# Router logits from rows that are not yet normalised, and a last output tile computed strip by strip

## What was changed

The residual sum `pre` is turned and multiplied with router weights scaled by the LayerNorm gain; mean, deviation and LayerNorm bias enter the 40 logits afterwards (`folded`, made once from the column sums of the scaled weights). Group and expert logits become one vector of 40 with eight places for the groups. VectorE centres `h`, ScalarE scales it and GpSimd adds the bias. Router and counting products take other places between TensorE's steps, and tile 4 is computed first in strip 0 over all steps, then in strip 1. The order of ScalarE's work behind the last tile changes too.

```diff
-            sp.dma_start(w_router[:, :, 4:36], d["w_router"][0].rearrange("(k p) n -> p k n", p=P)).then_inc(small_in, 16)
+            sp.dma_start(w_router[:, :, ROUTED_AT:ROUTED], d["w_router"][0].rearrange("(k p) n -> p k n", p=P)).then_inc(small_in, 16)
+            for x, name in enumerate(("ln1_g", "ln1_b")):
+                sp.dma_start(ln_rows[KT * x:KT * (x + 1), :], d[name].rearrange("o (k p) -> (o k) p", p=P)).then_inc(small_in, 16)
...
             def out_rows(b):
-                wait(pe, taken, b - 1)
+                wait(pe, pre_ready, 2 * (b - 1))
+                rows = slice(P * b, P * (b + 1))
                 for k in range(KT):
-                    if k == 6 and b > 0:
-                        turn_h(b - 1)
+                    if b == 0 and k == 6:
+                        turn_ln()
+                    if b == 1 and k == 2:
+                        fold()
+                    if b > 1 and k == 1:
+                        prefix(b - 2)
+                    if b > 0 and k == 3:
+                        turn(b - 1, 0)
+                        turn(b - 1, 1)
+                    if b > 0 and k == 6:
+                        router(b - 1, 0)
+                        router(b - 1, 1)
...
+            def out_rows_by_strip(b):
+                wait(pe, pre_ready, 2 * (b - 1))
+                rows = slice(P * b, P * (b + 1))
+                for x in range(2):
+                    out, cols = bank[b % 2][x][:], slice(512 * x, 512 * (x + 1))
+                    for k in range(KT):
+                        if x == 0 and k == 1:
+                            prefix(b - 2)
+                        if x == 0 and k == 3:
+                            turn(b - 1, 0)
+                            turn(b - 1, 1)
+                        if x == 0 and k == 6:
+                            router(b - 1, 0)
+                            router(b - 1, 1)
+                        if x == 1 and k == 5:
+                            prefix(b - 1)
+                        if x == 1 and k == 6:
+                            turn(b, 0)
+                        pe.matmul(out, m_hi[:, k, rows], w_hi[:, k, cols], start=(k == 0), stop=False)
+                        pe.matmul(out, m_lo[:, k, rows], w_hi[:, k, cols], start=False, stop=False)
+                        last = pe.matmul(out, m_hi[:, k, rows], w_lo[:, k, cols], start=False, stop=(k == KT - 1))
+                    last.then_inc(strip_done, 1)
+            def turn_ln():
+                pe.wait_ge(small_in, SMALL)
+                pe.transpose(ln_columns, ln_rows[:], ident[0:2 * KT, 0:2 * KT]).then_inc(ln_turned, 1)
+            def fold():
+                pe.wait_ge(fold_ready, 1)
+                pe.matmul(bank_c[:, 0:2 * ROUTED], ones[:], fold_in[:].rearrange("p x n -> p (x n)"), start=True, stop=True).then_inc(fold_done, 1)
...
-            for b in range(TB):
+            for b in range(TB - 1):
                 out_rows(b)
-                if b > 0:
-                    router(b - 1)
-                if b == 0:
-                    pe.wait_ge(consts_done, 1)
-                if b > 1:
-                    prefix(b - 2)
-            pe.wait_ge(taken, TB - 1)
+            out_rows_by_strip(TB - 1)
+            router(TB - 1, 0)
             table(0)
             table(1)
-            keep_busy(9)
-            turn_h(TB - 1)
-            router(TB - 1)
-            keep_busy(5)
-            prefix(TB - 2)
+            keep_busy(1)
+            turn(TB - 1, 1)
+            keep_busy(2)
+            router(TB - 1, 1)
             table(2)
-            keep_busy(6)
+            table(3)
+            keep_busy(11)
             prefix(TB - 1)
             keep_busy(4)
-            table(TB - 2)
             table(TB - 1)
-            keep_busy(22)
+            keep_busy(19)
...
+            for b in range(TB - 1):
+                take_root(b)
+                take_turned(b, 0)
+                take_turned(b, 1)
+                rescale(b)
+            take_turned(TB - 1, 0)
+            act.wait_ge(strip_done, 2 * TB)
+            act.wait_ge(keep["up_in"][0], 16)
+            split_up(0)
+            take_turned(TB - 1, 1)
+            take_root(TB - 1)
+            rescale(TB - 1)
+            split_up(1)
             split_up(2)
             split_up(3)
...
+            def add_bias(b):
+                for x, cols in enumerate(halves):
+                    g.wait_ge(rescaled, 2 * b + x + 1)
+                    g.tensor_tensor(h[:, b, cols], h[:, b, cols], ln_b[:, cols], ALU.add).then_inc(h_ready, 1)
...
+            def fold():
+                v.memset(b_router[:, GROUPS:ROUTED_AT], MASKED)
+                v.memset(w_scaled[:], 0.0)
+                v.memset(weighted_bias, 0.0)
+                v.drain()
+                v.wait_ge(ln_turned, 1)
+                for cols in (slice(0, GROUPS), slice(ROUTED_AT, ROUTED)):
+                    shape = (P, KT, cols.stop - cols.start)
+                    for x, to in enumerate((w_scaled[:], weighted_bias)):
+                        v.tensor_tensor(to[:, :, cols], w_router[:, :, cols], ln_columns[:, KT * x:KT * (x + 1)].rearrange("p (k a) -> p k a", a=1).to_broadcast(shape), ALU.mult)
+                v.drain()
+                v.tensor_reduce(fold_in[:, 0, :], w_scaled[:].rearrange("p k n -> p n k"), AX.X, ALU.add)
+                v.tensor_reduce(fold_in[:, 1, :], weighted_bias.rearrange("p k n -> p n k"), AX.X, ALU.add)
+                v.drain()
+                v.sem_inc(fold_ready, 1)
...
             def pick(b):
                 v.wait_ge(logits_done, b + 1)
-                v.tensor_tensor(group8[:, 0:GROUPS], tile_logits(b)[:, 0:GROUPS], b_router[:, 0:GROUPS], ALU.add)
-                v.tensor_tensor(logits[:], tile_logits(b)[:, GROUPS:GROUPS + EXPERTS], b_router[:, GROUPS:GROUPS + EXPERTS], ALU.add).then_inc(logits_taken, 1)
+                v.scalar_tensor_tensor(raw_logits[:], folded[:, 0, :], mv[:, b, 0:1], tile_logits(b), ALU.mult, ALU.add).then_inc(logits_taken, 1)
+                v.drain()
+                v.scalar_tensor_tensor(logits[:], raw_logits[:], rstd[:, b:b + 1], folded[:, 1, :], ALU.mult, ALU.add)
...
-            norm(0)
-            for b in range(1, TB):
+            fold()
+            norm(0)
+            take_fold()
+            pick(0)
+            for b in range(1, TB - 1):
                 norm(b)
-                if b > 1:
-                    select(b - 2, b - 1)
-                pick(b - 1)
-            pick(TB - 1)
+                select(b - 1, b)
+                pick(b)
+            last = TB - 1
+            v.wait_ge(x_loaded[last % 2], 16 * (last // 2 + 1))
+            add_rows(last, 0)
+            v.drain()
+            count_rows(last, 0)
+            select(last - 1, last)
+            add_rows(last, 1)
+            v.drain()
+            count_rows(last, 1)
+            variance(last)
+            v.drain()
+            center(last, 0)
+            invert(last)
+            center(last, 1)
+            pick(last)
...
-            select(TB - 2, TB)
+            select(TB - 1, TB)
```

More of the change, by code:

```diff
@@ L52 @@
 EXPERTS, PER_GROUP, GROUPS = 32, 8, 4
+ROUTED, ROUTED_AT = 8 + EXPERTS, 8
 DE = 256
@@ L1069, in route @@
         free = keep["ya"][:].rearrange("p k t -> p (k t)")
-        pre, hT = free[:, 0:2 * D].rearrange("p (b n) -> p b n", n=D), free[:, 2 * D:3 * D].rearrange("p (k c) -> p k c", k=KT)
+        pre, preT = free[:, 0:2 * D].rearrange("p (b n) -> p b n", n=D), free[:, 2 * D:3 * D].rearrange("p (k c) -> p k c", k=KT)
         ln_g, ln_b = free[:, 3 * D:4 * D], free[:, 4 * D:5 * D]
[L1072 to L1075, removed]
+        w_router, b_router, ln_rows = sb("w_router_sb", [P, KT, ROUTED]), sb("b_router_sb", [P, ROUTED]), sb("ln_rows", [2 * KT, P])
+        w_scaled = sb("w_scaled", [P, KT, ROUTED])
+        folded, fold_in = sb("folded", [P, 2, ROUTED]), sb("fold_in", [P, 2, ROUTED])
+        stats, mv, root, rstd, eps = sb("stats", [P, 12]), sb("mv", [P, TB, 2]), sb("root1", [P, TB]), sb("rstd", [P, TB]), sb("eps1", [P, 1])
+        raw_logits, logits = sb("raw_logits", [P, ROUTED]), sb("logits", [P, ROUTED])
+        top8, idx8 = sb("top8", [P, 8]), sb("idx8", [P, 8], U32)
         group_f, picks = sb("group_f", [P, 1]), sb("picks", [P, TB, 2])
@@ L1090, in route @@
         bank_table = bank[1][0]
-        tile_logits = lambda b: bank_l[:, 64 * b:64 * b + 36] if b < TB - 1 else bank_h[0][:, 0:36]
+        tile_logits = lambda b: bank_l[:, 64 * b:64 * b + ROUTED] if b < TB - 1 else bank_h[0][:, 0:ROUTED]
+        weighted_bias = place[:].rearrange("p b n c -> p (b n c)")[:, 0:KT * ROUTED].rearrange("p (k n) -> p k n", k=KT)
         w_loaded, rows_in = keep["w_out_in"], keep["rows_in"]
         x_loaded, h_stored = ([sem(f"{n}{x}") for x in range(2)] for n in ("x_loaded", "h_stored"))
-        small_in, split_hi, split_lo, out_done, taken = (sem(n) for n in ("small_in", "split_hi", "split_lo", "out_done", "taken"))
```

(135 more changed lines are left out.)

## The computation

```
h = layer_norm(ALPHA * x + merged @ w_out, ln1_g, ln1_b)
p_group = softmax(h @ w_group + b_group);  p_g, g_idx = top_k(p_group, 1)
logits_e = h @ w_router + b_router         # 32 experts, 8 of the chosen group count
top_vals, top_idx = top_k(logits_e of the group, 2)
weights = p_g * softmax(top_vals)
f = sum over the two experts of weight * ((silu(a) * b) @ w_down),  a, b = split(h @ w_gate_up)
out = layer_norm(ALPHA * h + f, ln2_g, ln2_b)
```

## The kernel as it stood

| | us |
|---|---|
| median of 3 runs | 1180.2 (1179.92 to 1181.32) |
| profiled execution | 1180.05, span 1178.2 |
| TensorE busy | 1151.9 (98% of the span) |
| VectorE busy | 739.4 (63%) |
| ScalarE busy | 596.4 (51%) |
| DMA | 210.64 MB, mean 179 GB/s |

### Its profile

One profiled execution on the slowest core, in us unless ns is written; L12 is line 12 of the kernel. 1 busy time (PEld: TensorE's weight loads), 2 busy tenths in 40 slices (PEclk: granted clock), 3 DMA queues, 4 the chain that ended last, 5 costly groups with the idle time before them and its releaser, 6 DMA issues. The chain is left out here.

```text
span 1178.2 us, 20110 instructions
## 1 busy us (share of the span) xinstructions
PE 1151.9 (98%) x7145; PEld 1021.2 (87%) x7145; DVE 739.4 (63%) x1353; ACT 596.4 (51%) x1007; POOL 87.4 (7%) x91
## 2 busy tenths in 40 slices
PE   8999999999999999999999999899999999999997
PEld 8999999999999999999988999788788888878873
DVE  3326345365454653645555865656899999989955
ACT  3233343434434334343465733313688888888952
POOL 0000000000000000000000000011222222222113
PEclk9999999999999999999999999999999999999999
DMA  6623425315252152531623335722799999999926
GB/s 203 170 78 93 125 66 152 95 51 154 76 151 76 53 151 76 136 98 51 176 73 88 92 112 186 254 96 85 286 367 352 371 352 373 374 362 373 373 81 267
DMA packets 178485, 210.64 MB, mean 179 GB/s; under 512 B 14055, under 2 KB 141544, under 8 KB 178429
## 3 DMA queue, kind: packets, MB, share of 16 engines
q1 hardware_dynamic: 155440, 188.07, 48.3%
q10 hardware_dynamic: 13644, 10.77, 2.9%
q0 software_dynamic: 9344, 11.03, 2.7%
HBM read 200.19 MB, written 32.71 MB: 198 GB/s over the span
## 5 line engine op out<-in xcount | busy, mean ns | idle before, releaser
L349 PE MATMUL bank_u<-x_hi,w_hi 128*128 128x320 f32 (+1 forms) x1024 | 326.6, 319 | 0.4 <-DVE x_lo L788 0.4
L350 PE MATMUL bank_u<-x_lo,w_hi 128*128 128x320 f32 (+1 forms) x1024 | 318.9, 311 | 0.0
L351 PE MATMUL bank_u<-x_hi,w_lo 128*128 128x320 f32 (+1 forms) x1024 | 318.1, 311 | 0.0
L349 PEld LDWEIGHTS bank_u<-x_hi,w_hi 128*128 128x128 f32 x1024 | 192.5, 188 | 8.6 <-issue 7.0
L350 PEld LDWEIGHTS bank_u<-x_lo,w_hi 128*128 128x128 f32 x1024 | 193.0, 188 | 0.0
L351 PEld LDWEIGHTS bank_u<-x_hi,w_lo 128*128 128x128 f32 x1024 | 192.8, 188 | 0.0
L783 DVE TENSOR_TENSOR w_lo<-w_raw,w_hi 128x1024 fp32r<-128x1024 f32 x80 | 97.8, 1222 | 114.6 <-ACT w_hi L554 113.9
L554 ACT CAST w_hi<-w_raw 128x1024 fp32r<-128x1024 f32 x80 | 83.5, 1043 | 42.0 <-issue 28.4
L1552 PE MATMUL banks<-w_hi_space,xT_hi 128*128 128x512 f32 x256 | 102.5, 400 | 0.0
L1554 PE MATMUL banks<-w_hi_space,xT_lo 128*128 128x512 f32 x256 | 99.8, 390 | 0.0
L1553 PE MATMUL banks<-w_lo_space,xT_hi 128*128 128x512 f32 x256 | 99.8, 390 | 0.0
(11 more groups left out here) (302 smaller groups left out, 2184.4 us busy)
## 6 DMA issues: line engine op xcount, KB each, us to landing
w_raw<-in_w_in SPq DMA_DIRECT2D x64, 512.0 KB, 4.2
first_up<-in_w_gate_up SPq DMA_DIRECT2D x16, 2048.0 KB, 12.0
second_up<-in_w_gate_up SPq DMA_DIRECT2D x16, 2048.0 KB, 12.1
first_down<-in_w_down SPq DMA_DIRECT2D x16, 1024.0 KB, 11.1
second_down<-in_w_down SPq DMA_DIRECT2D x16, 1024.0 KB, 11.1
k_cache<-in_cache_k SPq DMA_DIRECT2D x16, 512.0 KB
v_cache<-in_cache_v SPq DMA_DIRECT2D x16, 512.0 KB
w_raw<-in_w_branch SPq DMA_DIRECT2D x16, 512.0 KB, 4.3
```

Source lines behind the costliest of these rows:

```text
L349: pe.matmul(out, w_hi[:, u % 2, k, :], x_hi[:, k, cols], start=(k == 0), stop=False)
L350: pe.matmul(out, w_hi[:, u % 2, k, :], x_lo[:, k, cols], start=False, stop=False)
L351: last = pe.matmul(out, w_lo[:, u % 2, k, :], x_hi[:, k, cols], start=False, stop=(k == KT - 1))
```

## Timing with the edit

The edit cost 0.74% of the run time.

The changed kernel takes 1188.7 us (1187.5 to 1188.8) against 1180.1 us: a ratio of 1.0074 with a 95% interval of 1.0062 to 1.0086, 8.7 us slower. The forecast was 1183.6 us (its sum of 3.3 us on 1180.2 gives 1183.5), 1178.8 to 1188.0: the right direction, and more than half of the loss missed.

A forecast was written before the change was run, and what follows sets the result against it. TensorE was the limit until the output products end, then a serial VectorE chain to the token table, gather and first expert. Terms: 2.8 + 3.5 - 4.0 + 1.0 = 3.3 us slower; predicted 1183.6 us, range 1178.8 to 1188.

The forecast's parts named there:

- TensorE stands about 2.8 us for the small loads: Tile 0, before step 6: the transpose of the LayerNorm rows waits for all small loads, so TensorE idles about 2.8 us.
- About 3.5 us of work moves ahead of the end of the products: Before the products end, TensorE also takes tile 3's router (1.71), two prefixes (0.57 each), half a turn and the fold.
- The chain behind the products gets 4.0 us shorter: From the products' end to the token table: 13.2 us instead of 17.2, with ScalarE's exponential ending 11.8 us after the products.
- Sharing costs the gather about 1 us: At the gather of rows: the second expert's load starts nearer to it, and sharing costs about 1 us, an estimate.

## Looking back

### Why the forecast had the direction and missed the size

The main cause of the 8.7 us is that the first rows' gather now runs into the load of the second expert's weights. With that load moved to the end of the products, and nothing else, the changed kernel took 1183.1 us beside 1179.7 for the kernel before: 5.3 us of the loss are gone. The kernel before, with nothing but that load held back, took 1185.7 us beside 1179.7. The second cause is TensorE's wait for the LayerNorm rows in tile 0: with those rows loaded first and a wait of their own, the changed kernel took 1186.2 us, and 2.1 us are gone.

- **"TensorE stands about 2.8 us for the small loads" held.** The wait was 2.38 us in the trace and 2.1 us in the time. It could be read from the trace before, where the last small load released VectorE at 757.57 us.
- **"About 3.5 us of work moves ahead of the end of the products" was nearly right.** The products ended 7.3 us later. Of that, 2.4 is the wait, and 0.7 is a longer stretch of low clock at the start of tile 0 (granted clock 0.50 instead of 0.66 between 746 and 750 us). The old kernel with only its load delayed also showed 0.50 there and ended its products at 813.7 instead of 812.1 (1.0 of it because the stage began later), so this differs from one execution to the next and is not the change's. The other 4.2 us, by subtraction, are the moved router, prefixes, turn and fold.
- **"The chain behind the products gets 4.0 us shorter" held in size:** 17.2 to 12.8 us, 4.4. Its reason was only half right. ScalarE's exponential did end late, 11.3 us behind the products (11.8 forecast), but VectorE was no sooner: its selection ended 0.2 us after it, partly because GpSimd's bias additions held it up.
- **"Sharing costs the gather about 1 us" is the step that failed.** It cost 5.5 us in the trace and 5.3 us in the time. The forecast saw that the second expert's load starts nearer to the gather, and then put 1 us for it without working it out from any row. In the trace the gather grew from 4.0 to 7.6 us, landing only about when the load's queue emptied. TensorE had 4.6 us of fillers for a wait that was now longer, stood 4.8 us, and came back at a granted clock of 0.50, which stretched the turns and fillers up to the first expert from 4.7 to 6.6 us. So the term was 3.6 + 1.9. The numbers for it were there: the last transfer queued with the load, a broadcast issued at 820.55 us, took 12.8 us to land in the kernel before, so that it ended 14.8 us after the load's start at 818.5. The rows landed at 834.3, 1 us behind that end. Started at 826.6 the same queue ends near 841.4, close to the 840.75 at which the rows came. That the gather waits for the end of the queue is argued from this agreement; the runs show that it is long when the load starts 5 to 7 us ahead of it.
- **The shorter chain itself made this worse.** The load starts when the last rows are normalised, 7.2 us behind the products, much as before (6.4). The token table came 10.8 us after the load's start before and 5.6 us after the change. What was saved between the two had served as time for the load.

By the sum of the parts: 7.3 - 4.4 + 3.6 + 1.9 = 8.4 us at the first expert, of 8.7 in the span; the experts behind it only shift (303.6 us before and 304.1 after, from the first expert's first product to the last expert's last). The three other terms, 2.8 + 3.5 - 4.0 = 2.3 us in the forecast, came to 7.3 - 4.4 = 2.9, so the direction was no luck.

The Trainium skill says in "DMA: Bandwidth & Descriptors", section "Issuing engines are not separate DMA queues", that DMAs started by different engines run on the same 16 DMA engines and interleave. The runs agree: a gather issued by GpSimd took 7.6 us beside a load issued by SyncE, and the first rows came 3.5 us after the issue with the load out of the way.

What stays open is the last 1.8 us with both moves made (1181.5 us beside 1179.7). In the trace of that kernel the first expert starts 1.5 us late: the moved TensorE work outweighs the shorter chain, and about 0.6 us are fillers at a granted clock of 0.50 behind a wait of 2.0 us. But the experts took 2.1 us less in that execution, and it ended 0.7 us ahead of the trace before. So the place of the 1.8 us is not shown, and no run put the moved work back.

### What to carry to other kernels

When a change shortens a chain that ends in a small, urgent transfer, look up which large transfers start before it and when the last of them lands: here a gather behind a 3 MB load took 7.6 us, and 3.5 us with the load out of the way. Issue bulk loads as soon as their buffer is free rather than behind the last step of the chain that they run beside. Size TensorE's filler products for the wait that results (no run here tried that): once it ran dry for 4.8 us, it came back at half clock. A small load that TensorE waits for between its products goes to the head of the queue with a semaphore of its own.

### What the hardware showed that was not expected

Some VectorE operations last until GpSimd's operation beside them is over. Timeline of GpSimd and VectorE in the changed kernel's last tile, behind a line of VectorE from tile 0's pick, where GpSimd was idle:

```profile
772.58 0.26 DVE L1432 SCALAR_TENSOR_TENSOR logits<-raw_logits,rstd,folded 128x40 f32<-128x40 f32 x1
...
823.67 2.54 POOL L1342 TENSOR_TENSOR yc<-yc,ya 128x512 f32<-128x512 f32 x2 [2.44 <-ACT yc L1297]
...
823.96 1.05 DVE L1432 SCALAR_TENSOR_TENSOR logits<-raw_logits,rstd,folded 128x40 f32<-128x40 f32 x1
...
825.49 0.74 DVE L1437 TENSOR_TENSOR shifted<-logits,top 128x4 f32<-128x4 f32 x1
```

The 40-element operation took 1.05 us instead of 0.26 and the 4-element one 0.74; they end at 825.0 and 826.2, where GpSimd's two additions end (1.27 us each). The MAX8 of one input that started between them, at 825.09, took its usual 0.17 us. The Trainium skill describes this in "SBUF — State Buffer", section "SBUF: two separate sides": VectorE, with two inputs from SBUF, and a GpSimd operation that reads SBUF share a port pair, and whichever starts first holds it for its whole instruction. The trace agrees, with 0.8 and 0.6 us lost. Operations with a single tile as input were held up too: two of 128x128 (`place`) took 2.30 us beside the additions of tile 3, and 0.48 us at 795 us, where GpSimd was idle. Without the 1.4 us the token table would have come about 0.2 us sooner, an estimate: VectorE goes on only when ScalarE's exponential is there, and that ended 0.2 us before the selection.

A DMA's issue can wait, too: SyncE stood 5.65 us on issuing a load of 4 KB behind some 3.5 MB of loads and the router's weights in small rows. With the LayerNorm rows moved to the head of the list, SyncE stood 4.31 us on issuing the router's weights instead. A late place in the list delayed the start of the load, not only its end.
